# Sparse-attention stage of a streaming encoder: prompt tiles taken large and small in turn

## What was changed

The list of prompt units is put in another order: tiles 7 and 0 for the first group, then for the second, then tiles 6 and 1, 5 and 2, 4 and 3. Even steps take the values of a large tile (and the logits of a small one), odd steps the values of a small tile (and the logits of a large one). Samples are begun at the ends of steps -1, 1, 3, ..., 13 and finished at the ends of steps 0, 2, ..., 14; before, they were begun at the ends of steps 1 to 8 and finished at the ends of steps 2 to 9. All else, such as the step at which a unit's buffers are used again, is computed from these lists.

```diff
-        PG = [("p", i, g) for i in range(NPT) for g in range(KVH)]
+        PG = [("p", i, g) for q in range(NPT // 2) for g in range(KVH) for i in (NPT - 1 - q, q)]
         NPG = len(PG)
         NG_ALL = NPG + DEC_B
-        S_STEP = {1 + b: ("s", b, 0) for b in range(DEC_B)}
+        S_STEP = {2 * b - 1: ("s", b, 0) for b in range(DEC_B)}
         STEPS = range(-1, NPG)
```

## The computation

```python
def sparse_attention(q, qi, wi, q_chunk, k_all, v_all, ki_all, k_chunk, top_k):
    sc = jnp.einsum('bqhd,bsd->bqhs', qi, ki_all, preferred_element_type=jnp.float32)
    score = jnp.einsum('bqhs,bqh->bqs', jax.nn.relu(sc), wi.astype(jnp.float32))
    ...
    _, idx = lax.top_k(score, top_k)
    ...
    logits = jnp.einsum('bqgrd,bqkgd->bqgrk', qg, k_sel, preferred_element_type=jnp.float32) * ATTN_SCALE
    logits = jnp.where(valid[:, :, None, None, :], logits, -jnp.inf)
    p = jax.nn.softmax(logits, axis=-1)
    o = jnp.einsum('bqgrk,bqkgd->bqgrd', p.astype(v_sel.dtype), v_sel)
```

## The kernel as it stood

| what | value |
|---|---|
| median of 3 runs | 1518.26 us (1509.2 to 1518.95) |
| profiled execution, its own time | 1511.94 us |
| its span | 1510.3 us |
| PE busy / DVE / ACT / POOL | 1350.4 / 744.5 / 379.4 / 587.3 us |
| first logits of the attention stage | 662.75 us |
| logits of one sample, start to end | 680.37 to 682.09 us |
| granted clock, 0 to 640 us and 640 to 1300 us | 0.98 and 0.93 |

### Profiler output for the unedited kernel

One profiled execution on the slowest core, in us unless ns is written; L12 is line 12 of the kernel. 1 busy time (PEld: TensorE's weight loads), 2 busy tenths in 40 slices (PEclk: granted clock), 3 DMA queues, 4 the chain that ended last, 5 costly groups with the idle time before them and its releaser, 6 DMA issues.

```text
span 1510.3 us, 19866 instructions
## 1 busy us (share of the span) xinstructions
PE 1350.4 (89%) x7149; PEld 1048.1 (69%) x7149; DVE 744.5 (49%) x1922; ACT 379.4 (25%) x875; POOL 587.3 (39%) x841
## 2 busy tenths in 40 slices
PE   3799999999999999989999989999988848999950
PEld 3776899999979999975655555555444436888840
DVE  2324588888989988714344431221233331222237
ACT  4433322221221212234444541000111112222212
POOL 5720256869772135544555560000011122333314
PEclk9999999999999999988999999999999968999985
DMA  6200131321213221052110006513400056999957
GB/s 221 76 15 15 43 98 36 96 72 32 63 48 119 75 88 29 1 183 75 59 30 1 0 1 225 229 47 105 132 29 29 28 140 183 304 302 298 309 213 286
DMA packets 133705, 163.69 MB, mean 108 GB/s; under 512 B 17538, under 2 KB 109218, under 8 KB 132466
## 3 DMA queue, kind: packets, MB, share of 16 engines
q1 hardware_dynamic: 117921, 129.31, 27.0%
q0 software_dynamic: 12112, 26.02, 5.2%
q10 hardware_dynamic: 3584, 7.18, 1.3%
HBM read 137.80 MB, written 39.21 MB: 117 GB/s over the span
## 4 chain that ended last, share of the span: by engine, by line
PE 82%; POOL 7%; DVE 4%; ACT 3%; DMA 2%; issue 2%; ACTq 1%; SPq 0%; POOLq 0%; DVEq 0%
PE bank L713 10%; PE bank L714 10%; PE bank L715 10%; PE bank L971 9%; PE bank L960 8%; PE bank L1027 8%; PE bank L861 5%; PE bank L897 4%; PE bank L1033 4%; PE bank L884 3%; PE bank L832 2%; PE bank L800 2%; PE bank L1020 2%; POOL region_t L1849 2%; PE bank L922 2%
## 5 line engine op out<-in xcount | busy, mean ns | idle before, releaser
L1434 DVE MAX8 small<-region_kv 128x8 f32<-128x272 f32 (+4 forms) x241 | 190.2, 828 | 51.3 <-DVE region_kv L1439 51.2
L713 PE MATMUL bank<-h_hi,w_hi 128*128 128x384 f32 (+1 forms) x576 | 196.1, 340 | 0.0
L714 PE MATMUL bank<-h_lo,w_hi 128*128 128x384 f32 (+1 forms) x576 | 196.1, 340 | 0.0
L1439 DVE MATCH_REPLACE8 region_kv<-small,region_kv 128x272 f32<-128x272 f32 (+4 forms) x241 | 195.5, 818 | 0.0
L715 PE MATMUL bank<-h_hi,w_lo 128*128 128x384 f32 (+1 forms) x576 | 194.4, 338 | 0.0
L1691 POOL TENSOR_TENSOR w_lo<-w_stage,w_hi 128x512 fp32r<-128x512 f32 x72 | 92.2, 1314 | 173.2 <-ACT w_hi L1107 173.0
L971 PE MATMUL bank<-region_t,region_h 128*128 128x512 f32 x288 | 137.8, 641 | 1.2 <-DVE region_h L1533 1.2
L1849 POOL TENSOR_SCALAR region_t<-region_t,small 128x144 f32<-128x144 f32 (+7 forms) x64 | 112.5, 1767 | 56.3 <-DVE small L1489 56.0
L713 PE MATMUL bank<-w_hi,h_hi 128*128 128x256 f32 x448 | 131.7, 294 | 1.4 <-ACT region_q L1167 1.4
L714 PE MATMUL bank<-w_lo,h_hi 128*128 128x256 f32 x448 | 127.4, 284 | 0.0
L715 PE MATMUL bank<-w_hi,h_lo 128*128 128x256 f32 x448 | 127.4, 284 | 0.0
(11 more groups left out here) (224 smaller groups left out, 2297.4 us busy)
## 6 DMA issues: line engine op xcount, KB each, us to landing
w_stage<-in_w_in SPq DMA_DIRECT2D x72, 256.0 KB, 3.2
region_q<-in_wg SPq DMA_DIRECT2D x12, 512.0 KB
region_q<-in_wu SPq DMA_DIRECT2D x12, 512.0 KB
region_q<-in_wd SPq DMA_DIRECT2D x12, 512.0 KB
region_h<-in_wg SPq DMA_DIRECT2D x12, 512.0 KB
region_h<-in_wu SPq DMA_DIRECT2D x12, 512.0 KB
region_h<-in_wd SPq DMA_DIRECT2D x12, 512.0 KB
gated_pool_scratch<-region_q POOLq DMA_DIRECT2D x8, 576.0 KB, 3.1
```

The costliest lines, as they stand in the source:

```text
L713: mm(out, st_hi(k), mv_hi(k), start=(k == 0), stop=False)
L714: mm(out, st_hi(k), mv_lo(k), start=False, stop=False)
L1434: nc.vector.max(m8[:, q, :], x).then_inc(dve_c, 1)
L1439: nc.vector.match_replace(x, m8[:, q, :], x, TAKEN).then_inc(dve_c, 1)
```

## Timing with the edit

The edit cost 1.4% of the run time.

| | before | after |
|---|---|---|
| median | 1518.26 us (5 runs) | 1539.49 us (5 runs) |
| lowest to highest | 1509.2 to 1518.95 | 1533.12 to 1541.39 |
| ratio, 95% interval | | 1.0144, 1.0122 to 1.0166 |
| span of the profiled execution | 1510.3 us | 1531.5 us |
| busy PE / DVE / ACT / POOL | 1350.4 / 744.5 / 379.4 / 587.3 | 1349.9 / 741.3 / 381.2 / 586.9 |

The kernel became slower by 1.4%, about 21 us. No engine was busy for longer by more than 2 us. Columns: window, length, busy time and instructions of PE, PEld, DVE, ACT and POOL, granted clock, DMA share, GB/s.

A forecast was written before the change was run, and what follows sets the result against it. TensorE was taken to bound the attention stage; waits of about 27 us against 13.4 us before made 13 us more, with clock effects put at nothing to 5 us. Forecast 1531 us, range 1512 to 1547.

The forecast's parts named there:

- Only waits move, no work: Attention stage: the change leaves all TensorE work in place and moves only its order, so the sum is one of waits.
- The waits of the new order: Attention stage: TensorE's waits for GpSimd's four multiplications, at the start and after odd steps, about 27 us together.
- The waits of the kernel before: Attention stage, old order: first transposes' waits for GpSimd's multiplications, taken as 13.4 us in 8 places.
- the likeliest of the three outcomes: Whole kernel: time within 1% of the kernel before, chance 0.48.
- the next one: Whole kernel: slower by over 1%, chance 0.43.
- A slower clock after the gaps: TensorE, attention stage: more and longer gaps cost clock, against fewer slow stretches among first small tiles; nothing to 5 us.
- The strongest way to the other side: Attention stage: spaced logits had delayed the chain, spread samples cover gaps; most of 13.4 us goes, 1500 us; faster 0.09.

## Looking back

### Why the prediction was right, and which step was off

The main cause: in the new order a large tile's softmax runs while TensorE has only a small tile's values, so TensorE waits for GpSimd's four multiplications. Its waits for them rose from 8.5 to 30.0 us, in a stage that became 22.5 us longer and a kernel that became 21 us slower (1518.26 to 1539.49 us). With the multiplications cut to 16 keys in both kernels they took 1504.7 and 1505.44 us: the difference was gone.

The change has two halves, and they work on each other. Each half was run without the other; the attention stage of the four profiled executions:

| tiles | samples | kernel, median | stage | PE's waits for GpSimd | PE busy | clock |
|---|---|---|---|---|---|---|
| old order | old place | 1518.26 us | 256.3 us | 8.5 us | 240.3 us | 0.94 |
| new order | old place | 1528.13 us | 267.4 us | 20.1 us | 239.8 us | 0.93 |
| old order | new place | 1497.95 us | 240.5 us | 3.5 us | 228.7 us | 0.99 |
| new order | new place | 1539.49 us | 278.8 us | 30.0 us | 241.5 us | 0.93 |

The kernel before took 1516.8 us when it was timed beside the two middle rows. So the new order of tiles costs about 10 us where the samples stay, and about 40 us where they are spread: in the stage 26.5 us of waits, and 12.8 us of PE's busy time for the same 1032 instructions, at a clock of 0.93 in place of 0.99. Below, an odd step is one that multiplies a small tile's probabilities with the values while a large tile's are being prepared.

- **Only waits move, no work.** Held. PE's busy time in the stage went from 240.3 to 241.5 us, its idle time from 16.0 to 37.3 us.
- **The waits of the new order, worked out as GpSimd's chain less TensorE's work in the same step.** Held, with the sizes somewhat low. Expected were 7.5 us at the start, and 6, 5, 3.5, 3, 1.5, 0.5 and 0 us after the odd steps, 27 us in all; measured were 7.74, 5.61, 4.73, 4.11, 3.30, 2.40, 1.69 and 0.39 us, 30.0 us; none stood after an even step, as expected. The first odd step came out as reckoned (17.3 us from its start to the end of the chain, of which 11.6 us are the multiplications). The five waits after steps 5 to 13 were 0.3 to 1.2 us longer than expected each, 3.4 us in all: the chain doesn't shrink as its multiplications do. In step 11 these took 7.7 us, but GpSimd began 7.1 us into the step and stood idle 1.4 us between the heads, so 16.1 us passed from the step's start to the end of the chain.
- **The waits of the kernel before, put at 13.4 us.** This step missed. That number is the weight loads' idle time (PEld); PE's own idle time for the same releaser was 8.5 us. In these traces PEld stands idle for longer than PE at the same waits (13.4 against 8.5 us before, 33.8 against 30.0 us after), and the stage's length is PE's busy time and PE's gaps. The sum set PEld's idle time before against gaps of PE after. With 8.5 us in it, and 27 us as worked out, the change would have been 18.5 us and not 13 us; with the measured 30.0 us it is 21.5 us, of 22.5 us by which the stage grew. The forecast of 1531 us was too low by 8 us: 4.9 us from this, 3.0 us from the new waits. So the likeliest of the three outcomes, a time within 1% (0.48), did not come, and the next one, slower by over 1% (0.43), did.
- **A slower clock after the gaps, set against fewer slow stretches among the first small tiles, nothing to 5 us in all (the forecast took nothing).** Right in size, and both sides of it are in the traces. After the waits of 4 to 8 us four first transposes took 1.02 us in place of 0.60 us, but the stage's granted clock was 0.93 against 0.94, and busy time grew by 1.2 us. In the kernel before the clock was 0.69 to 0.84 in most stretches of 10 us up to 730 us and 1.00 in all from 740 to 880 us; in the changed kernel it was 0.74 and 0.83 in the stretches that hold the ends of the waits at 751 and 786 us. The Trainium skill, "TensorE: Matmul & The Clock Gate", section "What's actually happening", says that the default state is the throttled one and that activity lifts it; the trace agrees here, with a clock of 0.71 in the window that holds a 5.61 us wait and 1.00 in a window ahead of it; waits of this length are not all of it, as the stretch at 0.83 in the last section has none.
- **The strongest way to the other side: with many blocks the spaced logits delay the chain, and samples spread over all steps cover the gaps, 1500 us.** Both are real, but not enough in this order. The chain began 9.0 us into step 14 before and 5.7 us into step 1 after, 3.3 us sooner; TensorE's work in the step shrank by more, from 20.9 to 11.7 us. The samples' new place alone, with the old order of tiles, gave 1497.95 us, 1.1% faster, with 3.5 us of waits and a clock of 0.99. The new order alone, with the samples where they were, gave 1528.13 us, 0.8% slower. The two together are slower than either alone: in the new order the samples' old place had put their finishing work, 4.2 us each, into the waits after steps 3 to 9. Moving it away to the large tiles' steps brought the waits from 20.1 back to 30.0 us. With the samples finished in the small tiles' steps and the order of tiles kept, the waits were 16.7 us and the time 1522.06 us.

What stays open: why the samples' new place in the old order also raised the granted clock of the stage from 0.94 to 0.99, which is worth more there (11.6 us of PE's busy time) than the 5 us of waits that it took away, and why it doesn't do so in the new order. The waits for GpSimd are not the whole reason: with the multiplications cut and 1.4 us of such waits left, the changed kernel's stage had a clock of 0.94.

### What to carry to other kernels

In a pipeline in which step n multiplies with tile n and prepares tile n + 1, what has to be balanced within a step is the work of the engine that bounds it against the preparation of the next tile, and not the sum over two steps. In this kernel neighbours of like size came near it (8.5 us of waits), and large beside small left the long preparation uncovered in every second step (30.0 us). Where a step has such a gap, loose work belongs into that step: with the samples finished there the waits were 16.7 us. A change that moves both the order and the loose work is to be timed in its two halves: here one half alone gained 1.1%, the other alone cost 0.8%, and together they cost 1.4%, so the halves don't add up either. And when waits are summed, the same engine's idle time is to be taken before and after.

### What the runs showed of the hardware that was not expected

The clock of TensorE can differ by stretch without long gaps. From 690 to 740 us, first in the kernel before and then with the samples' new place alone:

```profile
690.00:740.00 50.00, 47.38 (x203) 27.85 (x203) 18.31 (x87) 18.78 (x49) 21.46 (x22) 0.83 0.21 66
```

```profile
690.00:740.00 50.00, 46.76 (x225) 29.10 (x226) 23.66 (x119) 24.71 (x64) 27.93 (x27) 1.00 0.15 46
```

PE was busy for 47.38 and 46.76 us of the 50 us, and yet the first had a granted clock of 0.83 and the second of 1.00, that is a part of the first at 1.2 GHz and all of the second at 2.4 GHz. PE's longest idle time in the stretch was 0.81 us in the first and 0.99 us in the second, so the length of the gaps doesn't tell them apart, and no experiment here went after it.

GpSimd's multiplication by one value per row costs much per column. Groups by line and shape in the changed kernel (busy us, mean ns of one, idle before), the last of them a multiplication by one value per row on VectorE in the experts' stage:

```profile
L1849 POOL TENSOR_SCALAR region_t<-region_t,small 128x1040 f32<-128x1040 f32 x8 | 23.2, 2918 | 21.5 <-DVE small L1489 21.4
...
L1849 POOL TENSOR_SCALAR region_t<-region_t,small 128x528 f32<-128x528 f32 x8 | 12.8, 1603 | 2.5 <-DVE small L1489 2.5
...
L1849 POOL TENSOR_SCALAR region_t<-region_t,small 128x400 f32<-128x400 f32 x8 | 10.1, 1283 | 1.0 <-DVE small L1489 1.0
...
L1627 DVE TENSOR_SCALAR region_t<-bank,small_i 128x512 f32<-128x512 f32 x32 | 24.0, 751 | 66.5 <-PE bank L1033 66.5
```

On GpSimd that is (2918 - 1283) / 640 = 2.55 ns per column, and 1603 ns for 528 columns where VectorE took 751 ns for 512. The Trainium skill, "GPSIMD Engine Reference", section "Engine selection", puts GpSimd at about half of VectorE's speed for elementwise work with two inputs and calls it roughly line-rate with one; this trace does not agree with the second, as GpSimd took about twice VectorE's time for a one-input multiplication of nearly the same size (VectorE's reads from a bank and not from SBUF).
